# Normed tokens with 520 words between channel tiles, split expert rows in four slots at four remainders of 256 bytes

## The edit

Two layouts in SBUF change; no instruction is added or taken away.

- `n_high` and `n_low` get a pitch of 520 words (2080 bytes) between channel tiles in place of 512 (2048 bytes). So the start of tile k moves by 32 k bytes. Both tiles together grow by 512 bytes.
- The high and low parts of the expert rows are no longer two tiles of four slots, but eight tiles of 4096 bytes, in the order high 0, low 0, high 1, low 1 and so on. Those of slot 0 lie at remainder 128 of 256 bytes, those of slots 1, 2 and 3 at 160, 192 and 0. The tiles behind them in the region move with them.
- Four tiles of the down stage (`w_ple_proj`, `w0_high`, `w0_low`, `p_t`, and `odd_rows_sum` behind them) start 512 bytes later.

```diff
+    def beside(self, remainder, of):
+        self.at += (remainder - self.at) % of
...
+U_REMAINDERS = (128, 160, 192, 0)
+TOKEN_PITCH = T + 8
...
-    m.nh = r.take("n_high", [P, KT, T], F32R)
-    m.nl = r.take("n_low", [P, KT, T], F32R)
+    m.nh = r.take("n_high", [P, KT, TOKEN_PITCH], F32R)[:, :, 0:T]
+    m.nl = r.take("n_low", [P, KT, TOKEN_PITCH], F32R)[:, :, 0:T]
...
-    u, uh, ul = take("u", [P, RING, KT, P]), take("u_high", [P, RING, KT, P], F32R), take("u_low", [P, RING, KT, P], F32R)
+    u = take("u", [P, RING, KT, P])
+    uh, ul = [], []
+    for n, remainder in enumerate(U_REMAINDERS):
+        for x, name in ((uh, "high"), (ul, "low")):
+            r.beside(remainder, 256)
+            x.append(take(f"u_{name}{n}", [P, KT, P], F32R))
+    r.beside(0, 32)
...
-            dve.tensor_tensor(ul[:, n, :, :], u[:, n, :, :], bits32(uh[:, n, :, :]), ALU.subtract).then_inc(low, 1)
+            dve.tensor_tensor(ul[n][:, :, :], u[:, n, :, :], bits32(uh[n][:, :, :]), ALU.subtract).then_inc(low, 1)
...
-            act.activation(uh[:, n, :, :], u[:, n, :, :], ACT.Copy).then_inc(high, 1)
+            act.activation(uh[n][:, :, :], u[:, n, :, :], ACT.Copy).then_inc(high, 1)
...
-                products(pe, m.ps[:, n, :], [(uh[:, n, k, :], ul[:, n, k, :]) for k in range(KT)],
+                products(pe, m.ps[:, n, :], [(uh[n][:, k, :], ul[n][:, k, :]) for k in range(KT)],
...
-    r = m.region(AT_SCORES + 80, AT_END - KB_DOWN)
+    r = m.region(AT_SCORES + 80.5, AT_END - KB_DOWN)
```

## What the kernel has to compute

```python
def peer_ffn(x, w_query, sub_keys, expert_u, expert_v):
    t = x.reshape(b * l, d)
    qry = (t @ w_query).reshape(nt, PEER_HEADS, 2, PEER_QDIM // 2)
    s = jnp.einsum('thzd,hzkd->thzk', qry.astype(f32), sub_keys.astype(f32))
    top_s, top_i = lax.top_k(s, PEER_TOPK)
...
    best_s, best_pos = lax.top_k(cand_s, PEER_TOPK)
    idx = jnp.take_along_axis(cand_i, best_pos, axis=-1)
    gate = jax.nn.softmax(best_s, axis=-1)
...
        act = jax.nn.gelu(jnp.einsum('td,thkd->thk', tb, expert_u[ib]).astype(f32), approximate=False)
        wts = (act * gb).astype(tb.dtype)
        return jnp.einsum('thk,thkd->td', wts, expert_v[ib])
```

## Where the time went without the edit

| what | before |
|---|---|
| median time | 2323.38 us (2321.92 and 2324.83) |
| span of the profiled execution | 2319.3 us |
| PE busy | 2253.3 us (97%) |
| PE weight loads busy | 1877.8 us (81%) |
| VectorE busy | 1516.4 us (65%) |
| ScalarE busy | 906.7 us (39%) |
| GpSimd busy | 1146.4 us (49%) |
| mean granted TensorE clock | 0.993 of full speed |

### One profiled run, no edit

How to read it: one execution, slowest core, us unless ns; L and a number is a source line. 1 busy time by engine, 2 the same in 40 slices (tenths; PEclk the granted TensorE clock), 3 DMA queues, 4 the chain that set the end, 5 groups by cost and what they waited for, 6 DMA issues and landing times.

```text
span 2319.3 us, 31042 instructions
## 1 busy us (share of the span) xinstructions
PE 2253.3 (97%) x10876; PEld 1877.8 (81%) x10876; DVE 1516.4 (65%) x3551; ACT 906.7 (39%) x1433; POOL 1146.4 (49%) x946
## 2 busy tenths in 40 slices
PE   8999899899989999999999999999999999999998
PEld 6787688788878888888888888888888888888886
DVE  4544566677764444048888888884238887878783
ACT  6454455344434333243333333333323233333343
POOL 3433232766534434326676666666516665565510
PEclk9999999999999999999999999999999999999999
DMA  4222011223445232224444444446569999999940
GB/s 169 90 74 88 14 53 46 94 99 105 136 154 181 84 134 110 90 69 141 149 146 141 150 146 140 150 145 213 177 225 339 391 379 352 346 363 346 363 176 37
DMA packets 160321, 394.71 MB, mean 170 GB/s; under 512 B 27376, under 2 KB 93168, under 8 KB 149872
## 3 DMA queue, kind: packets, MB, share of 16 engines
q1 hardware_dynamic: 125424, 326.32, 40.0%
q0 software_dynamic: 34816, 67.41, 7.9%
HBM read 328.45 MB, written 65.21 MB: 170 GB/s over the span
## 4 chain that ended last, share of the span: by engine, by line
PE 69%; DVE 1%; ACT 1%; issue 0%; DMA 0%; DVEq 0%
PE ps L1329 13%; PE ps L180 11%; PE ps L182 11%; PE ps L181 11%; PE ps L2392 8%; PE ps L2391 8%; PE ps L2390 8%; PE ps L1663 1%; PE ps L2442 1%; PE ps L1412 0%; PE ps L2420 0%; ACT ffn_norm_scaled_sb L1554 0%; DMA merge_slots_sb<-w_gates 0%; DVE h_sb L1372 0%; PE ps L1596 0%
## 5 line engine op out<-in xcount | busy, mean ns | idle before, releaser
L1911 POOL DMA_INDIRECT g_dense<-up_gates_summed_sb,up_gate_at_sb x384 | 412.9, 1075 | 258.5 <-issue 215.4
L180 PE MATMUL ps<-n_high_sb,up_u_high_sb 128*128 128x512 f32 x1024 | 398.4, 389 | 0.0
L182 PE MATMUL ps<-n_high_sb,up_u_low_sb 128*128 128x512 f32 x1024 | 398.4, 389 | 0.0
L181 PE MATMUL ps<-n_low_sb,up_u_high_sb 128*128 128x512 f32 x1024 | 398.3, 389 | 0.0
L2390 PE MATMUL ps<-down_v_high_sb,down_w_high_sb 128*128 128x512 f32 x768 | 298.8, 389 | 0.0
L2392 PE MATMUL ps<-down_v_high_sb,down_w_low_sb 128*128 128x512 f32 x768 | 298.8, 389 | 0.0
L2391 PE MATMUL ps<-down_v_low_sb,down_w_high_sb 128*128 128x512 f32 x768 | 298.8, 389 | 0.0
L1754 DVE TENSOR_TENSOR up_u_low_sb<-up_u_sb,up_u_high_sb 128x1024 fp32r<-128x1024 f32 x128 | 156.3, 1222 | 143.6 <-ACT up_u_high_sb L1930 143.1
L2310 ACT ACTIVATE down_v_high_sb<-down_v_sb 128x1024 fp32r<-128x1024 f32 x120 | 125.8, 1048 | 311.6 <-PE ps L2392 303.1
L2132 POOL DMA_INDIRECT expert_rows_sb<-expert_v,chosen_expert_sb x128 | 154.5, 1207 | 172.8 <-DVE h_sb L2182 63.1
L1942 ACT ACTIVATE up_gelu_sb<-ps 128x512 f32<-128x512 f32 x128 | 76.5, 598 | 407.5 <-PE ps L182 407.4
(11 more groups left out here) (353 smaller groups left out, 4701.6 us busy)
## 6 DMA issues: line engine op xcount, KB each, us to landing
up_u_sb<-expert_u SPq DMA_DIRECT2D x128, 512.0 KB, 3.9
down_v_sb<-expert_v SPq DMA_DIRECT2D x32, 2048.0 KB, 12.0
a_dense<-up_gelu_sb SPq DMA_DIRECT2D x128, 256.0 KB, 2.2
g_dense<-nought_sb SPq DMA_DIRECT2D x8, 3072.0 KB, 10.8
down_gelu_sb<-a_dense SPq DMA_DIRECT2D x32, 768.0 KB, 4.8
down_gates_sb<-g_dense SPq DMA_DIRECT2D x32, 768.0 KB, 6.3
w_slots_sb<-w_conv SPq DMA_DIRECT2D x19, 1024.0 KB, 4.8
query_slots_sb<-peer_query SPq DMA_DIRECT2D x8, 1024.0 KB, 6.3
```

The lines of the kernel that those rows point to most:

```text
L180: pe.matmul(out, ah, bh, start=k == 0, stop=False)
L181: pe.matmul(out, ah, bl, start=False, stop=False)
L182: last = pe.matmul(out, al, bh, start=False, stop=k == n - 1)
L1911: pool.indirect_dma_start(cells, at, summed[:, tt, k:k + 1], None).then_inc(stored[tt], 16)
```

## Forecast, written ahead of the run

TensorE was taken to bound the kernel where the change acts; the matmul pace, its only term, gave nought to a few us of gain from 2323.38 us, so 2321 us, with 8 chances in 10 for 2285 to 2335 us.

## Measured

New time over old: 1.0117, so slower.

The changed kernel takes 2349.64 us (2349.21 and 2350.07) against 2323.38 us: 1.0117 of the time before, with a 95% interval of 1.01 to 1.0134. It is slower by 26 us, beyond the range that was given. Beside the later runs the kernel before was timed again, seven executions each time, with medians of 2321.48 and 2321.04 us; against those the loss is 28 us.

What follows compares the result with a forecast made beforehand.

Steps and rivals of the forecast that it cites:

- TensorE bounds the kernel there: Up stage: TensorE busy for all 590.00 us of the long stretch, VectorE with 460.54 us and ScalarE 211.36 us of work.
- nothing depends on the writers of the slots: Up stage: no matmul waits for a split row; low part 1222 ns, high part 1053 ns per 5.45 us step.
- the only term: Whole kernel: no instruction added or removed, so only the matmul pace reaches the end; gain nought to a few us.
- a fixed cost: Up and down stages: some 13.5 ns per matmul beyond 213.3 ns, said not to come from where operands lie.
- a possible gain: Reads of weights and tokens may meet through the shared remainder: 41 us in the up stage, 59 us with projections and gates.
- the one slower end that it priced: Up stage, projections, mixer gates: tiles at odd multiples of 32 bytes read worse, 13.5 ns on 4,400 matmuls, 59 us, 2382 us.
- The hoped-for part: Up stage, projections, mixer gates: removing the whole 13.5 ns per matmul would give 2264 us; a part held more likely.

## Afterwards

### Why the prediction was wrong

The main cause of the 26 us: on TensorE the pace of a stream of fp32r matmuls depended on the distance, within 256 bytes, between the address from which the tokens are streamed and the address from which the next weights are read at the same time. Before the change that distance was nought for every large matmul, and each took 226.6 ns in the up stage. The new pitch brought eight distances into every stage that uses the normed tokens, and a matmul took 232.3 ns in the up stage: 5.7 ns more on 3072 matmuls, 17.5 us by that sum and 18.0 us in the trace. The stages before it that read the normed tokens (projections, gates, merge, queries) lost another 10.2 us and the end 0.8 us. That makes the 29.0 us between the two traced executions; the medians are 26 us apart.

- That TensorE bounds the kernel there, and that nothing depends on the writers of the slots, was right. The low part took 1222 ns before and after, and no matmul of the up stage waited for it.
- That the only term is the pace of the matmuls was right too. The failed step is the size given to it. The prediction noted 13.5 ns for each matmul beyond the 213.3 ns that it gave to 512 columns. It took the equal pace of two stages with different tiles (227 ns and 227.5 ns) as a sign of a fixed cost and put the effect at nought to a few us of gain. The equal pace showed only that equal remainders give equal pace. The prediction itself noted that all these tiles share their remainder, and used that only for a possible gain. It did not ask what leaving the common remainder could cost; the one slower end that it priced rested on the start of a tile by itself. The term was +5.7 ns for each matmul of the up stage, 29 us with the other stages.
- What was named as the way to a slower end had the right place (the normed tokens), but more than twice the size (13.5 ns on some 4,400 matmuls, 2382 us) and another mechanism: starts at odd multiples of 32 bytes read worse. It also left the queries, the merge and the gate at the end out of its count, which read the normed tokens as well. With tokens and split expert rows both 32 bytes later the up stage ran 2604 matmuls in 590 us, exactly as before; the same shift made the projections and queries, whose weights had stayed, slower (395 ns for a matmul of the queries instead of 389), and the kernel took 2332.82 us against 2321.48. So no start is bad by itself; only the distance is.
- Which part did it: the token pitch alone (520 words instead of 512) gave 2351.14 us against 2321.48, the whole loss. The four slots alone, at remainders 128, 160, 192 and 0, gave 2337.37 us, and there the slot that shared the tokens' remainder kept 227.1 ns a matmul, while those 32, 64 and 128 bytes off it took 232.5 to 232.9. The two losses do not add up: with the pitch in place every slot already meets all distances, and moving the slots as well changed nothing (232.4 and 232.3 ns).
- How little is needed: with only the low parts of the weights moved by 32 bytes, one load of three, the kernel took 2341.83 us against 2321.04, and the matmul that streams beside that load became the longest, 400 ns against 389. The matmul whose own weights were the shifted ones kept its 389 ns, so the remainder of a matmul's own weights does not explain it.
- The hoped-for part, those 13.5 ns, was not touched by any layout that was run; the mean of the up stage never fell below 226.6 ns.
- That 256 bytes is a period, and no larger number has to match, shows in the kernel before: by its layout the tokens and the expert rows of the up stage lie an odd multiple of 256 bytes apart, `down_v0_high` and `down_w1_high` of the down stage an even one, and both stages have 389 ns a matmul. Half of it is none: with 128 bytes of distance a matmul took 232.5 ns.

What stays open is how the cost is shared out. With the expert rows stepped by 32 bytes a channel tile like the tokens, which leaves one load of three 32 bytes off, a matmul took 231.2 ns (the kernel 2346.31 us against 2321.48, because the other stages stayed slow); with the low weights shifted it took 233.2, though there too one load of three was off. In both the cost spread over matmuls that stream beside a load at the right distance. With the low weights shifted the longest matmul was the one beside the load that is off (400 ns); with both stepped it was the one before that (396 ns, the one beside 392 ns). Distances other than 32, 64 and 128 bytes were not tried alone, and no run shows why the cost carries on.

The Trainium skill, "TensorE: Matmul & The Clock Gate", section "Step-by-step: what each phase is for", says that TensorE's connection to SBUF has "two independent read ports", one for the streamed operand and one for the weights. Taken alone, that lets one expect that the place of the weights does not matter to the streaming. The measurements here differ, 226.6 ns or 232.3 ns by address alone, and the measurement decides. Where the two reads meet, no run here shows.

### What to carry to other kernels

Where weight loads overlap the streaming of the matmul before, give the streamed and the stationary operands the same remainder of 256 bytes, and keep it through every tile and slot: pitches that are multiples of 256 bytes do so without thought. Here (fp32r, 128x512) that is 226.6 ns a matmul against 231 to 233 ns; other types and shapes were not measured. Before moving a tile by a few words, look up which matmuls read it and what their partner is, on both sides. An even pace in all stages of a trace is no proof that layout does not matter, if all stages share the same alignment.

### What was not expected of the hardware

- The cost is fixed for a given sequence of addresses, not random: with the low weights 32 bytes off, the three matmuls of a channel tile had means of 395, 400 and 389 ns over 1024 matmuls each, and those of the second all lay between 392 and 401 ns, those of the third between 389 and 395 ns.
- It holds for both roles. Where the tokens are the stationary operand, a shift of theirs by 32 bytes slowed the matmuls as well: in the mixer's merge the three groups took 405, 401 and 401 ns on average instead of 398, 397 and 396. The first of them, in the kernel before:

```profile
L1329 PE MATMUL ps<-merge_high_sb,n_high_sb 128*128 128x512 f32 x128 | 50.9, 398 | 6.7 <-DVE merge_low_sb L1291 6.7
```

and with the tokens (and the split expert rows) 32 bytes later, while the streamed `merge_high` and `merge_low` stayed:

```profile
L1329 PE MATMUL ps<-merge_high_sb,n_high_sb 128*128 128x512 f32 x128 | 51.9, 405 | 6.9 <-DVE merge_low_sb L1291 6.9
```

- A matmul's busy time rose without any wait in the trace: no view of waits shows this cost, only the durations and the counts.
